# Turning the hidden layer of a feed-forward block on TensorE instead of on VectorE and GpSimd

## The chip, the cores and the metric

The kernel runs on one core of a Trainium2 chip. The metric is the device time of one execution in microseconds (us). Before the change three executions took 1162.4, 1163.68 and 1162.79 us; the median is 1162.79 us.

## The reference

Two blocks of two layers each work on one sequence of 256 tokens, 1024 wide, in float32. Each of the four layers is a mixer (a gated convolution with pooling; attention with forget gates and a conformer convolution; twice dilated attention with gated linear attention) and a gated feed-forward part. Only the feed-forward part is touched here:

```python
def swiglu(x, w_in, w_out):            # layers 0 and 1
    h = x @ w_in
    return (jax.nn.silu(h[..., :D_FF]) * h[..., D_FF:]) @ w_out

def swiglu_2(h, w_gate, w_up, w_down): # layers 2 and 3
    return (jax.nn.silu(h @ w_gate) * (h @ w_up)) @ w_down
```

The hidden width D_FF is 2816.

## The kernel before, in words

**Three passes.** Every big product keeps float32 precision with rounded operands: each operand is split into a high part (rounded to TensorE's float32r) and a low part (what the rounding left). A product is then three matmuls into one PSUM bank: high by high (L578), high by low (L579), low by high (L580), each 128x128 by 128x512.

**Units.** Weights come in units of 128 x 1024 numbers. SyncE's queue loads a unit into one of 12 slots (two DMAs), ScalarE makes its high part (L1178), VectorE its low part (L1579), TensorE uses it in 12 matmuls and signals `w_used`, which frees the slot.

**The feed-forward part.** Stage C makes the hidden layer in 11 chunks of 256 hidden columns (gate and up side by side in a bank of 512). A chunk takes 4 units, so 48 matmuls: for each of the two token tiles t = 0, 1 there are 24. `first_chunks` does chunks 0 and 1 tile by tile (tile 0 of both, then tile 1 of both); the chunks 2 to 10 run in a hardware loop over `joint_chunk`, three chunks to a pass, and use each unit for both tiles. When a tile of a chunk is complete, ScalarE computes silu of the gate half from PSUM (`silu_part`, L1480), VectorE multiplies it by the up half (`glu_part`, L2078) into `glu`, with tokens on the partitions. Stage D (`down`) multiplies the hidden layer by the down weights in 22 units; for that the hidden layer has to stand with hidden columns on the partitions, in `h_hi` and `h_lo`. Each chunk therefore has to be turned.

**How it is turned.** Per chunk: VectorE transposes 32x32 squares of `glu` into `turned` (`glu_turn`, two instructions), GpSimd moves these squares to their final partitions in 16 copies (`move`, L2214) into `moved`, ScalarE makes the high part from `moved` (`ffn_split`, L1487) and VectorE the low part (L2093). The split of chunk c stands on ScalarE and VectorE two chunks later, before the silu and the product of chunk c + 2.

**What sets the order.** Nothing is scheduled by a planner: each engine has its own instruction stream, in the order of the code, and semaphores hold the streams together. `glu_done` counts products, `h_turned`, `h_moved`, `h_high`, `h_low` count the steps of a turned chunk. In stage C the banks 0, 2, 6, 7, 1 and 3 hold chunks. Bank 4 (`tb[:, 0]`) serves the transposes of x at the start of the stage and is free after that.

Of the kernel before, what the change touches and what calls it, by code (L numbers as in the profile page):

```python
# [12 lines left out]
P = 128  # L13
# [150 lines left out]
def blocks_kernel(nc, a, out):  # L164
    ctx = ExitStack()
    with ctx:
# [35 lines left out]

        silu, at_s = place("silu", [P, 2, NT, FC], F32)
        glu, _ = place("glu", [P, 2, NT, FC], F32)


        turned, _ = place("turned", [P, LOOP, 4, 2, NT, 32], F32)
        moved, _ = place("moved", [P, LOOP, 4, 2 * NT, 32], F32)
        assert top[0] <= nc.SBUF_PARTITION_SIZE_BYTES, top[0]


# [151 lines left out]
        acc_done, last_half = sem("acc_done"), sem("last_half")  # L363
        a_out = sem("a_out")
        silu_done, glu_done = sem("silu_done"), sem("glu_done")
        h_turned, h_moved, h_high, h_low = stage("h_turned", NC), stage("h_moved", NC), stage("h_high", NC), stage("h_low", NC)
        bounds = list(range(NB))
        x_turned, x_high, x_low = (stage(n, 4, bounds) for n in ("x_turned", "x_high", "x_low"))
        acc_read = stage("acc_read", NT, bounds)
# [203 lines left out]
        def _(pe):  # L573
# [126 lines left out]
            def down(l):  # L700


                joint = KF - KD

                pe.wait_ge(glu_done, glu_at(l, NC - 2, 1))
                for k in range(joint):
                    if k % 2 == 0:
                        pe.wait_ge(h_low.sem, h_low.at(l, k // 2))
                    rows_unit(Unit(U_D[l] + k), h_hi[:, k, :], h_lo[:, k, :], k == 0, False, (0, 1)).then_inc(w_used, 1)
                final = l + 1 == len(LAYERS)  # L710
                for t in range(NT - final):
                    for k in range(joint, KF):
                        if t == 0 and k % 2 == 0:
                            pe.wait_ge(h_low.sem, h_low.at(l, k // 2))
                        if t == 1 and k == joint + turn_after(2 * l + 1) and l + 1 < len(LAYERS):
                            turn_x(2 * l + 2, 0)
                        mm = rows_unit(Unit(U_D[l] + k), h_hi[:, k, :], h_lo[:, k, :], False, k == KF - 1, (t,))
                        if t == 1:
                            mm.then_inc(w_used, 1)
                        elif k == KF - 1:  # L720
                            mm.then_inc(acc_done, 1)

                if final:
                    for h in range(2):
                        for k in range(joint, KF):
                            mm = rows_unit(Unit(U_D[l] + k), h_hi[:, k, :], h_lo[:, k, :], False, k == KF - 1, (1,), (h,))
                            if h:
                                mm.then_inc(w_used, 1)
                        if h == 0:
                            mm.then_inc(last_half, 1)  # L730
# [384 lines left out]
                    turn_tile(y_part(l, first + t)[2], src[:, t, :], y_turned)  # L1115


            for l in every:
                hook = {"even": even_hook, "odd": odd_hook, "hyb": hyb_hook(l)}[LAYERS[l]]

                def free_in(c, t):
                    if c >= 2:
                        pe.wait_ge(a_out, out_at(l, c - 2, t))
                    elif l > 0:
                        pe.wait_ge(acc_read.sem, acc_read.at(2 * l - 1, t))

                if l == 0:
                    first_rows(hook)
                else:
                    first_chunks(l, "A", U_A[l], IN_BANK, free_in, hook)  # L1130
                for c in range(1 if l == 0 else 2, NA[l]):
                    joint_chunk([Unit(U_A[l] + 4 * c + q) for q in range(4)], c, IN_BANK[c % 2], free_in, hook)
                if LAYERS[l] == "even":
                    even_rest()
                elif LAYERS[l] == "odd":
                    odd_rest()
                else:
                    hyb_rest(l)

                def free_ffn(c, t):  # L1140
                    if isinstance(c, int):
                        pe.wait_ge(acc_read.sem, acc_read.at(2 * l, t))
                    else:

                        pe.wait_ge(glu_done, c * 2 + (2 * NC * l + t - 3))

                first_chunks(l, "C", U_C[l], FFN_BANK, free_ffn, lambda c, q: None)
                with pe.Fori(0, (NC - 2) // LOOP) as j:
                    for r in range(LOOP):
                        units = [Unit(U_C[l] + 4 * (2 + r) + q, j) for q in range(4)]  # L1150
                        joint_chunk(units, j * LOOP + (2 + r), FFN_BANK[(2 + r) % LOOP], free_ffn, lambda c, q: None)

                down(l)

        @block.scalar
        def _(act):
# [322 lines left out]
                    act.wait_ge(glu_done, c * 2 + (2 * NC * l + t - 1))  # L1479
                nc.scalar.activation(silu[:, FFN_BUF[r], t, :], ps[:, FFN_BANK[r][t], 0:FC], ACT.Silu).then_inc(silu_done, 1)  # L1480

            def ffn_split(l, c, r):

                act.wait_ge(h_moved.sem, c + h_moved.at(l, 0))
                dst = h_hi[:, :, :].rearrange("p (c b) (t a j) -> p c (b t) a j", b=2, t=NT, a=4)[:, c, :, :, :]
                src = moved[:, r, :, :, :].rearrange("p a f j -> p f a j")
                nc.scalar.activation(dst, src, ACT.Copy).then_inc(h_high.sem, 1)  # L1487


            first_split(0, 0)  # L1490
# [11 lines left out]
            for l in every:  # L1502
# [42 lines left out]
                silu_part(l, 1, 1, 0)  # L1545
                silu_part(l, 0, 0, 1)
                feed(U_C[l] + 4 + N_W)
                silu_part(l, 1, 1, 1)
                feed(U_C[l] + 8 + N_W)
                load_rows(2 * l + 1)  # L1550
# [3 lines left out]
                with act.Fori(0, (NC - 2) // LOOP) as j:  # L1554
                    for r in range(LOOP):
                        c = j * LOOP + (2 + r)
                        ffn_split(l, j * LOOP + r, r)
                        for t in range(NT):
                            silu_part(l, c, (2 + r) % LOOP, t)
                        for q in range(4):  # L1560
                            high(Unit(U_C[l] + 4 * (2 + r) + N_W + q, j))
                fed[0] += 4 * (NC - 2)
                ffn_split(l, NC - 2, (NC - 2) % LOOP)
                feed(U_D[l] + 14)
                ffn_split(l, NC - 1, (NC - 1) % LOOP)
                feed(U_D[l] + KF - KD + N_W)
                after_boundary(2 * l + 1, U_D[l] + KF)

# [2 lines left out]
        def _(dve):  # L1571
# [506 lines left out]
                V.tensor_tensor(glu[:, FFN_BUF[r], t, :], silu[:, FFN_BUF[r], t, :], ps[:, FFN_BANK[r][t], FC:2 * FC],  # L2078
                                ALU.mult).then_inc(glu_done, 1)

            def glu_turn(l, c, r, t):

                dve.wait_ge(glu_done, glu_at(l, c, t))
                ins = V.transpose(turned[:, r, :, :, t, :].rearrange("p q b j -> p b q j"), glu[:, FFN_BUF[r], t, :])  # L2084
                if t:
                    ins.then_inc(h_turned.sem, 1)

            def ffn_split(l, c, r):
                dve.wait_ge(h_high.sem, c + h_high.at(l, 0))
                hi, lo = (u[:, :, :].rearrange("p (c b) (t a j) -> p c (b t) a j", b=2, t=NT, a=4)[:, c, :, :, :]  # L2090
                          for u in (h_hi, h_lo))
                src = moved[:, r, :, :, :].rearrange("p a f j -> p f a j")
                V.tensor_tensor(lo, src, hi.bitcast(F32), ALU.subtract).then_inc(h_low.sem, 1)  # L2093

            V.memset(nbuf[:, 0:P + SEQ], 0.0).then_inc(blank_set, 1)
            first_split(0, 0)
# [11 lines left out]
            for l in every:  # L2108
# [22 lines left out]
                after_boundary(2 * l, U_C[l])  # L2131
                glu_part(l, 0, 0, 0)
                x_split(2 * l + 1, 1)
                glu_turn(l, 0, 0, 0)
                feed(U_C[l] + N_W)
                glu_part(l, 1, 1, 0)
                glu_part(l, 0, 0, 1)
                glu_turn(l, 1, 1, 0)
                glu_turn(l, 0, 0, 1)
                feed(U_C[l] + 4 + N_W)  # L2140
                glu_part(l, 1, 1, 1)
                glu_turn(l, 1, 1, 1)
                feed(U_C[l] + 8 + N_W)
                with dve.Fori(0, (NC - 2) // LOOP) as j:
                    for r in range(LOOP):
                        ffn_split(l, j * LOOP + r, r)
                        for t in range(NT):
                            glu_part(l, j * LOOP + (2 + r), (2 + r) % LOOP, t)
                        for t in range(NT):
                            glu_turn(l, j * LOOP + (2 + r), (2 + r) % LOOP, t)  # L2150
                        for q in range(4):
                            low(Unit(U_C[l] + 4 * (2 + r) + N_W + q, j))
                fed[0] += 4 * (NC - 2)
                ffn_split(l, NC - 2, (NC - 2) % LOOP)
                feed(U_D[l] + 14)
                ffn_split(l, NC - 1, (NC - 1) % LOOP)
                feed(U_D[l] + KF - KD + N_W)
                after_boundary(2 * l + 1, U_D[l] + KF)

# [2 lines left out]
        def _(pool):  # L2162
# [38 lines left out]
                        pool.wait_ge(spread2.sem, spread2.at(k, t))  # L2201
                        root(rstd2[:, one], ssq2[:, one], 1.0 / D, RMS_EPS, scaled2, 1)

            def move(l, c):

                r = c % LOOP
                pool.wait_ge(h_turned.sem, h_turned.at(l, c))
                if c >= LOOP:
                    pool.wait_ge(h_low.sem, h_low.at(l, c - LOOP))
                elif l > 0:  # L2210
                    pool.wait_ge(h_low.sem, h_low.at(l - 1, NC - 1))
                for part in range(4):
                    for q in range(4):
                        ins = nc.gpsimd.tensor_copy(  # L2214
                            moved[32 * q:32 * (q + 1), r, part, :, :].rearrange("p f j -> p (f j)"),
                            turned[32 * part:32 * (part + 1), r, q, :, :, :].rearrange("p b t j -> p (b t j)"))
                ins.then_inc(h_moved.sem, 1)

            for l in every:
                if LAYERS[l] == "odd":  # L2220
                    for t in range(NT):
# [7 lines left out]
                        pool.wait_ge(a_spread.sem, a_spread.at(l, t))  # L2229
                        root(a_rstd[:, t:t + 1], a_ssq[:, t:t + 1], 1.0 / HALF, RMS_EPS, a_scaled, 1)  # L2230
                boundary(2 * l)
                for c in range(NC):
                    move(l, c)
                boundary(2 * l + 1)


# [23 lines left out]
```

## Time and profile before

| | us |
|---|---|
| median of three runs | 1162.79 |
| the profiled execution, its own time | 1162.4 |
| its span, first to last instruction | 1160.5 |
| TensorE busy (matmuls) | 1148.3 |
| VectorE busy | 791.3 |
| ScalarE busy | 601.5 |
| GpSimd busy | 432.6 |

The time of an execution is 1.9 us longer than its span. "Busy" adds up the durations that the profiler records; for matmuls these overlap, since the next one starts before the last has drained, so what a matmul costs is read from the distance of two starts and not from its duration.

### The profile page before, as it was taken

The page shows a single profiled execution, that of the slowest core. Times are in us where ns is not written, and L with a number is a line of the kernel's source. Part 1 is how long each engine was busy: PE and PEld are TensorE (multiplying, and loading weights), DVE is VectorE, ACT ScalarE, POOL GpSimd, SP SyncE. Part 2 cuts the span into 40 slices and gives each one's busy share as a digit, 9 for nine tenths or more (in the row PEclk, how much of TensorE's full clock was granted, in tenths as well). Part 3 has the DMA queues.
Part 4 walks back from the last instruction along what each step waited for, and adds up shares of the span by engine and source line. Part 5 has one row for each costly group of instructions (what it writes and reads, how often), then busy time and mean ns, then how long its engine had stood idle before and what let it go on. Part 6 is the DMA issues. An engine that isn't in the chain of part 4 may idle for free.

```text
span 1160.5 us, 19434 instructions
## 1 busy us (share of the span) xinstructions
PE 1148.3 (99%) x6746; PEld 939.6 (81%) x6746; DVE 791.3 (68%) x1149; ACT 601.5 (52%) x896; POOL 432.6 (37%) x786
## 2 busy tenths in 40 slices
PE   9999999999999999999999999999999999999997
PEld 7887888888868888888778888888887778888886
DVE  5698766548897876654778777666466877865741
ACT  5555544425964554452556666445356666554530
POOL 0205878300001587830100119786010011788710
PEclk9999999999999999999999999999999999999999
DMA  9755765645734676654575168666548414866640
GB/s 336 246 167 188 256 189 193 197 147 179 255 93 145 203 236 195 198 190 155 165 237 157 33 194 271 197 192 192 163 148 272 163 56 145 263 191 198 193 152 36
DMA packets 161098, 214.30 MB, mean 185 GB/s; under 512 B 13137, under 2 KB 104953, under 8 KB 161024
## 3 DMA queue, kind: packets, MB, share of 16 engines
q1 hardware_dynamic: 155840, 201.52, 54.5%
q10 hardware_dynamic: 4896, 11.58, 3.0%
q8 instruction: 44, 0.72, 0.2%
q0 software_dynamic: 288, 0.23, 0.1%
q14 instruction: 30, 0.25, 0.1%
HBM read 212.22 MB, written 1.06 MB: 184 GB/s over the span
## 4 chain that ended last, share of the span: by engine, by line
PE 49%; DVE 2%; issue 0%; ACT 0%; POOL 0%; POOLq 0%; DVEq 0%; ACTq 0%
PE ps L578 15%; PE ps L580 14%; PE ps L579 14%; DVE w_lo L1579 1%; PE ps L950 1%; PE ps L746 1%; PE ps L1033 1%; PE ps L1008 1%; PE ps L754 0%; PE ps L980 0%; PE ps L761 0%; PE ps L1000 0%; PE ps L997 0%; DVE nbuf L1899 0%; PE ps L979 0%
## 5 line engine op out<-in xcount | busy, mean ns | idle before, releaser
L1579 DVE TENSOR_TENSOR w_lo<-raw,w_hi 128x1024 fp32r<-128x1024 f32 x377 | 454.6, 1245 | 96.8 <-ACT w_hi L1178 95.4
L1178 ACT ACTIVATE w_hi<-raw 128x1024 fp32r<-128x1024 f32 x377 | 382.2, 1056 | 127.3 <-DMA raw<-w_down 27.4
L2214 POOL COPY moved<-turned 32x128 f32<-32x128 f32 x704 | 386.0, 548 | 122.0 <-DVE turned L2084 93.8
L578 PE MATMUL ps<-w_hi,a_hi 128*128 128x512 f32 x1039 | 409.2, 394 | 2.1 <-DVE w_lo L1579 1.0
L580 PE MATMUL ps<-w_hi,a_lo 128*128 128x512 f32 x1039 | 404.8, 390 | 0.0
L579 PE MATMUL ps<-w_lo,a_hi 128*128 128x512 f32 x1039 | 404.5, 389 | 0.0
L578 PEld LDWEIGHTS ps<-w_hi,a_hi 128*128 128x128 f32 x1039 | 195.0, 188 | 44.7 <-DVE w_lo L1579 2.1
L580 PEld LDWEIGHTS ps<-w_hi,a_lo 128*128 128x128 f32 x1039 | 195.0, 188 | 40.9
L579 PEld LDWEIGHTS ps<-w_lo,a_hi 128*128 128x128 f32 x1039 | 195.2, 188 | 39.4
L578 PE MATMUL ps<-w_hi,h_hi 128*128 128x512 f32 x480 | 188.2, 392 | 0.5 <-DVE h_lo L2069 0.4
L580 PE MATMUL ps<-w_hi,h_lo 128*128 128x512 f32 x480 | 186.9, 389 | 0.0
L579 PE MATMUL ps<-w_lo,h_hi 128*128 128x512 f32 x480 | 186.8, 389 | 0.0
L2184 POOL TENSOR_SCALAR stat<-stat 128x1 f32<-128x1 f32 (+1 forms) x26 | 14.7, 566 | 425.5 <-ACT nbuf L1402 158.5
L1480 ACT ACTIVATE silu<-ps 128x256 f32<-128x256 f32 x88 | 33.8, 384 | 175.7 <-PE ps L580 175.4
L2078 DVE TENSOR_TENSOR glu<-silu,ps 128x256 f32<-128x256 f32 x88 | 36.9, 419 | 118.8 <-ACT silu L1480 118.8
L578 PEld LDWEIGHTS ps<-w_hi,h_hi 128*128 128x128 f32 x480 | 90.1, 188 | 20.0 <-DVE h_lo L2069 0.9
L580 PEld LDWEIGHTS ps<-w_hi,h_lo 128*128 128x128 f32 x480 | 90.1, 188 | 18.7
L579 PEld LDWEIGHTS ps<-w_lo,h_hi 128*128 128x128 f32 x480 | 90.2, 188 | 18.3
L2197 POOL TENSOR_SCALAR stat<-stat 128x1 f32<-128x1 f32 x8 | 2.4, 303 | 126.9 <-ACT squares L1225 126.9
L2093 DVE TENSOR_TENSOR h_lo<-moved,h_hi 128x512 f32 (+1 forms) x44 | 33.3, 756 | 16.5 <-ACT h_hi L1487 16.5
L1188 ACT ACTIVATE a_hi<-ps 128x512 fp32r<-128x512 f32 x28 | 15.3, 596 | 47.2 <-PE ps L746 47.1
L1487 ACT ACTIVATE h_hi<-moved 128x512 f32 (+1 forms) x44 | 27.2, 619 | 22.4 <-POOL moved L2214 22.4
(225 smaller groups left out, 726.8 us busy)
## 6 DMA issues: line engine op xcount, KB each, us to landing
raw<-ffn_w_in SPq DMA_DIRECT2D x176, 256.0 KB, 3.3
raw<-w_in SPq DMA_DIRECT2D x96, 256.0 KB, 3.8
raw<-ffn_w_out SPq DMA_DIRECT2D x88, 256.0 KB, 2.8
raw<-w_gate SPq DMA_DIRECT2D x88, 256.0 KB, 2.9
raw<-w_up SPq DMA_DIRECT2D x88, 256.0 KB, 3.1
raw<-w_down SPq DMA_DIRECT2D x88, 256.0 KB, 2.8
raw<-od_w_in SPq DMA_DIRECT2D x40, 256.0 KB, 3.7
raw<-ev_w_in SPq DMA_DIRECT2D x32, 256.0 KB, 6.3
```

Of the source, the lines that this page charges most:

```text
L578: nc.tensor.matmul(ps[:, bank, :], hi, wh, start=first, stop=False)
L579: nc.tensor.matmul(ps[:, bank, :], hi, wl, start=False, stop=False)
L580: return nc.tensor.matmul(ps[:, bank, :], lo, wh, start=False, stop=last)
L1178: nc.scalar.activation(w_hi[:, v.slot, :], raw[:, v.slot, :], ACT.Copy).then_inc(w_high, 1)
L1188: nc.scalar.activation(a_hi[:, 4 * h:4 * h + 4, P * t:P * (t + 1)], tb[:, h, :].rearrange("p (b n) -> p b n", b=4), ACT.Copy).then_inc(x_h ...
L1480: nc.scalar.activation(silu[:, FFN_BUF[r], t, :], ps[:, FFN_BANK[r][t], 0:FC], ACT.Silu).then_inc(silu_done, 1)
L1487: nc.scalar.activation(dst, src, ACT.Copy).then_inc(h_high.sem, 1)
L1579: V.tensor_tensor(w_lo[:, v.slot, :], raw[:, v.slot, :], w_hi[:, v.slot, :].bitcast(F32), ALU.subtract).then_inc(w_low, 1)
L2078: V.tensor_tensor(glu[:, FFN_BUF[r], t, :], silu[:, FFN_BUF[r], t, :], ps[:, FFN_BANK[r][t], FC:2 * FC], ALU.mult).then_inc(glu_done, 1)
L2093: V.tensor_tensor(lo, src, hi.bitcast(F32), ALU.subtract).then_inc(h_low.sem, 1)
L2184: chain.step(nc.gpsimd.tensor_scalar(dst, src, scale, eps, ALU.mult, ALU.add))
L2214: ins = nc.gpsimd.tensor_copy(moved[32 * q:32 * (q + 1), r, part, :, :].rearrange("p f j -> p (f j)"), turned[32 * part:32 * (part + 1), r ...
```

## The change

The two VectorE transposes and the 16 GpSimd copies of each chunk are taken out, with their buffers. In their place TensorE turns a chunk with four 128x128 transposes into PSUM bank 4 (`turn_ffn`), and ScalarE and VectorE read the split's source from that bank. TensorE does it in the middle of the next chunk, after that chunk's second unit (for chunk 0: after the second unit of tile 1 of chunk 1; for chunk 10: after the second unit of stage D). `turn_ffn` waits for the chunk's products and for the low part of the chunk before, which frees bank 4. The split of chunk c now stands one chunk later instead of two, and in stage D both remaining splits become one.

```diff
+            def turn_ffn(l, c, buf):
+                pe.wait_ge(glu_done, glu_at(l, c, 1))
+                if not isinstance(c, int) or c > 0:
+                    pe.wait_ge(h_low.sem, c + h_low.at(l, 0) - 1)
+                for b in range(2):
+                    for t in range(NT):
+                        tr = nc.tensor.transpose(tb[:, 0, SEQ * b + P * t:SEQ * b + P * (t + 1)],
+                                                 glu[:, buf, t, P * b:P * (b + 1)], ident)
+                tr.then_inc(h_turned.sem, 1)
...
-                first_chunks(l, "C", U_C[l], FFN_BANK, free_ffn, lambda c, q: None)
+                first_chunks(l, "C", U_C[l], FFN_BANK, free_ffn, lambda c, q: turn_ffn(l, 0, 0) if (c, q) == (1, 1) else None)
...
-                        joint_chunk(units, j * LOOP + (2 + r), FFN_BANK[(2 + r) % LOOP], free_ffn, lambda c, q: None)
+                        before = FFN_BUF[(1 + r) % LOOP]
+                        joint_chunk(units, j * LOOP + (2 + r), FFN_BANK[(2 + r) % LOOP], free_ffn,
+                                    lambda c, q: turn_ffn(l, j * LOOP + (1 + r), before) if q == 1 else None)
...
# stage D, TensorE
                 for k in range(joint):
+                    if k == 2:
+                        turn_ffn(l, NC - 1, FFN_BUF[(NC - 1) % LOOP])
...
# ScalarE
-            def ffn_split(l, c, r):
-                act.wait_ge(h_moved.sem, c + h_moved.at(l, 0))
-                dst = h_hi[:, :, :].rearrange("p (c b) (t a j) -> p c (b t) a j", b=2, t=NT, a=4)[:, c, :, :, :]
-                src = moved[:, r, :, :, :].rearrange("p a f j -> p f a j")
-                nc.scalar.activation(dst, src, ACT.Copy).then_inc(h_high.sem, 1)
+            def ffn_split(l, c):
+                act.wait_ge(h_turned.sem, c + h_turned.at(l, 0))
+                dst = h_hi[:, :, :].rearrange("p (c b) n -> p c b n", b=2)[:, c, :, :]
+                nc.scalar.activation(dst, blocks(0), ACT.Copy).then_inc(h_high.sem, 1)
...
                 silu_part(l, 0, 0, 1)
                 feed(U_C[l] + 4 + N_W)
+                ffn_split(l, 0)
                 silu_part(l, 1, 1, 1)
...
-                        ffn_split(l, j * LOOP + r, r)
+                        ffn_split(l, j * LOOP + (1 + r))
...
# VectorE: glu_turn and its eight calls are gone, ffn_split reads blocks(0)
...
# GpSimd: move and the loop over its calls are gone
```

TensorE's stream in the loop of stage C, the boundary between the second and the third unit of a chunk, before (L578 to L580 are the three passes, L605 is register arithmetic for the wait on a unit):

```order
L580 MATMUL ps<-w_hi,a_lo 128x512
L605 REGISTER_ALU
L578 MATMUL ps<-w_hi,a_hi 128x512 [waits w_low]
L579 MATMUL ps<-w_lo,a_hi 128x512
L580 MATMUL ps<-w_hi,a_lo 128x512
```

The same boundary after the change (the lines of the passes are L574 to L576 now; L1124 is the transpose):

```order
L576 MATMUL ps<-w_hi,a_lo 128x512
L1118 ISA
L1124 MATMUL ps<-const,glu 128x128 [waits h_low,glu_done]
L1124 MATMUL ps<-const,glu 128x128 x3
L601 REGISTER_ALU
L574 MATMUL ps<-w_hi,a_hi 128x512 [waits w_low]
L575 MATMUL ps<-w_lo,a_hi 128x512
L576 MATMUL ps<-w_hi,a_lo 128x512
```

Four transposes, one register instruction and a wait for two semaphores stand between two units that followed each other directly; nothing is taken out of this stream.

VectorE's stream in the same loop, one chunk, before:

```order
L2093 ISA [waits h_high]
L2093 TENSOR_TENSOR h_lo<-moved,h_hi 128x512
L2074 ISA
L2078 TENSOR_TENSOR glu<-silu,ps 128x256 [waits h_turned,silu_done]
L2074 REGISTER_ALU
L2078 TENSOR_TENSOR glu<-silu,ps 128x256 [waits h_turned,silu_done]
L2084 STREAM_TRANSPOSE turned<-glu 128x2x4x32 [waits glu_done] x2
L1578 REGISTER_ALU
L1579 TENSOR_TENSOR w_lo<-raw,w_hi 128x1024 [waits w_high]
```

And after (L2087 is the product, L2093 the low part, L1588 a unit's low part):

```order
L2091 REGISTER_ALU
L2093 ISA [waits h_high]
L2093 TENSOR_TENSOR h_lo<-ps,h_hi 128x512
L2083 ISA
L2087 TENSOR_TENSOR glu<-silu,ps 128x256 [waits h_turned,silu_done]
L2083 REGISTER_ALU
L2087 TENSOR_TENSOR glu<-silu,ps 128x256 [waits h_turned,silu_done]
L1587 REGISTER_ALU
L1588 TENSOR_TENSOR w_lo<-raw,w_hi 128x1024 [waits w_high]
```

The two transposes are gone, the split reads PSUM (`ps`) instead of `moved`, and it is that of the chunk just before.

## Rows read from the trace of the kernel before

**Rows 1.** The page: busy time, TensorE's slices, its granted clock; last the chain.

```profile
PE 1148.3 (99%) x6746; PEld 939.6 (81%) x6746; DVE 791.3 (68%) x1149; ACT 601.5 (52%) x896; POOL 432.6 (37%) x786
PE   9999999999999999999999999999999999999997
PEclk9999999999999999999999999999999999999999
...
PE 49%; DVE 2%; issue 0%; ACT 0%; POOL 0%; POOLq 0%; DVEq 0%; ACTq 0%
```

**Rows 2.** Waits of TensorE: us in total, times, longest; first and last of nine.

```profile
PE ps L616 <- DVE nbuf L2095: 1.3, 1, 1.3
...
PE ps L578 <- DVE w_lo L1590: 0.3, 1, 0.3
```

**Rows 3.** Windows of stages C and D: us, busy (x instructions) by engine, PEclk, DMA.

```profile
120.00:200.00 80.00, 80.00 (x355) 66.24 (x354) 53.05 (x67) 40.05 (x53) 66.18 (x122) 1.00 0.66 206
208.00:256.00 48.00, 48.00 (x213) 39.74 (x212) 23.70 (x24) 16.71 (x17) 8.51 (x15) 1.00 0.50 155
```

**Rows 4.** Timeline of TensorE around eight transposes, stage B: start, duration, instruction.

```profile
79.92 0.40 PE L580 MATMUL ps<-w_hi,h_lo 128*128 128x512 f32 x1
80.16 1.04 PE L746 MATMUL ps<-const,x 128*128 128x128 f32 x8
80.95 0.48 PE L578 MATMUL ps<-w_hi,h_hi 128*128 128x512 f32 x1
...
82.17 0.39 PE L580 MATMUL ps<-w_hi,h_lo 128*128 128x512 f32 x1
```

**Rows 5.** Timeline of TensorE around four transposes, stage A of layer 1.

```profile
292.90 0.39 PE L580 MATMUL ps<-w_hi,a_lo 128*128 128x512 f32 x1
293.13 0.60 PE L754 MATMUL ps<-const,o_d 128*128 128x128 f32 x4
293.49 0.48 PE L578 MATMUL ps<-w_hi,a_hi 128*128 128x512 f32 x1
...
294.73 0.39 PE L580 MATMUL ps<-w_hi,a_lo 128*128 128x512 f32 x1
```

**Rows 6.** Lines of TensorE by form: count, busy us, mean ns, idle before.

```profile
L578 PE MATMUL ps<-w_hi,a_hi 128*128 128x512 f32 x1039 | 409.2, 394 | 2.1 <-DVE w_lo L1579 1.0 <-DVE a_lo L1597 0.8 <-DVE w_lo L1590 0.3
L746 PE MATMUL ps<-const,x 128*128 128x128 f32 x48 | 6.2, 272 | 0.0
```

**Rows 7.** Lines by form: what goes, and what reads another source.

```profile
L2214 POOL COPY moved<-turned 32x128 f32<-32x128 f32 x704 | 386.0, 548 | 122.0 <-DVE turned L2084 93.8
L2084 DVE STREAM_TRANSPOSE turned<-glu 128x256 f32<-128x256 f32 x88 | 34.1, 422 | 0.1
L2093 DVE TENSOR_TENSOR h_lo<-moved,h_hi 128x512 f32 x36 | 27.4, 762 | 8.0 <-ACT h_hi L1487 8.0
L1487 ACT ACTIVATE h_hi<-moved 128x512 f32 x36 | 22.2, 618 | 11.4 <-POOL moved L2214 11.4
L1604 DVE TENSOR_TENSOR a_lo<-ps,a_hi 128x512 fp32r<-128x512 f32 x28 | 18.1, 686 | 12.5 <-ACT a_hi L1188 12.5
L1188 ACT ACTIVATE a_hi<-ps 128x512 fp32r<-128x512 f32 x28 | 15.3, 596 | 47.2 <-PE ps L746 47.1
```

**Rows 8.** Timeline of layer 0, tile 1: chunk 1 starts, product of chunk 0, third unit starts.

```profile
100.81 0.39 PE L578 MATMUL ps<-w_hi,a_hi 128*128 128x512 f32 x1
101.43 0.42 DVE L2078 TENSOR_TENSOR glu<-silu,ps 128x256 f32<-128x256 f32 x1 [1.15 <-ACT silu L1480]
103.53 0.39 PE L578 MATMUL ps<-w_hi,a_hi 128*128 128x512 f32 x1
```

**Rows 9.** Timeline of layer 1: chunk 2 starts, product of chunk 1, third unit starts.

```profile
395.05 0.39 PE L578 MATMUL ps<-w_hi,a_hi 128*128 128x512 f32 x1
396.81 1.23 DVE L1579 TENSOR_TENSOR w_lo<-raw,w_hi 128x1024 fp32r<-128x1024 f32 x1 [0.52 <-ACT w_hi L1178]
397.95 0.41 DVE L2078 TENSOR_TENSOR glu<-silu,ps 128x256 f32<-128x256 f32 x1
400.49 0.39 PE L578 MATMUL ps<-w_hi,a_hi 128*128 128x512 f32 x1
```

**Rows 10.** Timeline of layer 1 in the loop: a chunk starts, product, splits, third unit.

```profile
427.69 0.39 PE L578 MATMUL ps<-w_hi,a_hi 128*128 128x512 f32 x1
428.38 0.42 DVE L2078 TENSOR_TENSOR glu<-silu,ps 128x256 f32<-128x256 f32 x1 [0.83 <-ACT silu L1480]
432.59 0.62 ACT L1487 ACTIVATE h_hi<-moved 128x512 f32 x1
433.13 0.39 PE L578 MATMUL ps<-w_hi,a_hi 128*128 128x512 f32 x1
437.50 0.39 ACT L1480 ACTIVATE silu<-ps 128x256 f32<-128x256 f32 x1 [4.29 <-PE ps L580]
```

More of the change, by code:

```diff
@@ L204, in blocks_kernel @@
         glu, _ = place("glu", [P, 2, NT, FC], F32)
-        turned, _ = place("turned", [P, LOOP, 4, 2, NT, 32], F32)
-        moved, _ = place("moved", [P, LOOP, 4, 2 * NT, 32], F32)
         assert top[0] <= nc.SBUF_PARTITION_SIZE_BYTES, top[0]
@@ L365, in blocks_kernel @@
         silu_done, glu_done = sem("silu_done"), sem("glu_done")
-        h_turned, h_moved, h_high, h_low = stage("h_turned", NC), stage("h_moved", NC), stage("h_high", NC), stage("h_low", NC)
+        h_turned, h_high, h_low = stage("h_turned", NC), stage("h_high", NC), stage("h_low", NC)
         bounds = list(range(NB))
@@ L1562, in _ @@
                 fed[0] += 4 * (NC - 2)
-                ffn_split(l, NC - 2, (NC - 2) % LOOP)
-                feed(U_D[l] + 14)
-                ffn_split(l, NC - 1, (NC - 1) % LOOP)
+                ffn_split(l, NC - 1)
                 feed(U_D[l] + KF - KD + N_W)
@@ L2079, in glu_part, with ffn_split @@
                                 ALU.mult).then_inc(glu_done, 1)
[L2081 to L2088, printed above, removed]
+            def ffn_split(l, c):
                 dve.wait_ge(h_high.sem, c + h_high.at(l, 0))
[L2090 to L2093, printed above, removed]
+                hi, lo = (u[:, :, :].rearrange("p (c b) n -> p c b n", b=2)[:, c, :, :] for u in (h_hi, h_lo))
+                V.tensor_tensor(lo, blocks(0), hi.bitcast(F32), ALU.subtract).then_inc(h_low.sem, 1)
             V.memset(nbuf[:, 0:P + SEQ], 0.0).then_inc(blank_set, 1)
@@ L2133, in _ @@
                 x_split(2 * l + 1, 1)
-                glu_turn(l, 0, 0, 0)
                 feed(U_C[l] + N_W)
@@ L2137, in _ @@
                 glu_part(l, 0, 0, 1)
-                glu_turn(l, 1, 1, 0)
-                glu_turn(l, 0, 0, 1)
                 feed(U_C[l] + 4 + N_W)
+                ffn_split(l, 0)
                 glu_part(l, 1, 1, 1)
-                glu_turn(l, 1, 1, 1)
                 feed(U_C[l] + 8 + N_W)
@@ L2145, in _ @@
                     for r in range(LOOP):
-                        ffn_split(l, j * LOOP + r, r)
+                        ffn_split(l, j * LOOP + (1 + r))
                         for t in range(NT):
                             glu_part(l, j * LOOP + (2 + r), (2 + r) % LOOP, t)
-                        for t in range(NT):
-                            glu_turn(l, j * LOOP + (2 + r), (2 + r) % LOOP, t)
                         for q in range(4):
@@ L2153, in _ @@
                 fed[0] += 4 * (NC - 2)
-                ffn_split(l, NC - 2, (NC - 2) % LOOP)
-                feed(U_D[l] + 14)
-                ffn_split(l, NC - 1, (NC - 1) % LOOP)
+                ffn_split(l, NC - 1)
                 feed(U_D[l] + KF - KD + N_W)
@@ L2202, in boundary @@
                         root(rstd2[:, one], ssq2[:, one], 1.0 / D, RMS_EPS, scaled2, 1)
[L2204 to L2217, printed above, removed]
             for l in every:
@@ L2231, in _ @@
                 boundary(2 * l)
-                for c in range(NC):
-                    move(l, c)
                 boundary(2 * l + 1)
```

## The prediction

> **What bounds the kernel now.** I read the page's busy line first, then TensorE's slices, then its waits. TensorE is busy 99% of the span, in 39 of 40 slices nine tenths or more, at a granted clock of nine tenths or more throughout, and the chain that ended last spends 49% of the span on TensorE and 2% on the next engine [rows 1]. The waits close the question: the engine waits in only nine places, the largest 1.3 us, the smallest 0.3 us [rows 2], so at most 9 x 1.3 = 11.7 us in all. VectorE (68%), ScalarE (52%) and GpSimd (37%) all run beside it [rows 1]. The kernel is one stream of matmuls, and what is added to that stream is paid in full unless it fills a wait.
>
> The price in a dense stream is the distance of starts, not the recorded duration. In the loop of stage C two units, 24 matmuls, run from 427.69 to 433.13 [rows 10]: 5.44 / 24 = 0.2267 us each, though each is recorded with 0.39.
>
> **The change, part by part.**
>
> *Removed: the copies and VectorE's transposes.* 704 copies on GpSimd with 386.0 us, 88 transposes on VectorE with 34.1 us [rows 7]. Neither engine holds TensorE in stage C: none of this is on the path, and I count it at 0. What it frees is idle time. An upper limit for a gain is that all waits of TensorE vanish, 11.7 us; but the waits that the views name are at the start of the kernel and at low parts of weights [rows 2], not at the hidden layer, so I take 0 here.
>
> *Added: four transposes per chunk on TensorE.* 4 layers x 11 chunks = 44 groups. The price of a group is read where the same operation (128x128 float32, identity as one operand) already stands in a full stream. Four transposes: the matmul ahead starts at 292.90, the sixth behind at 294.73. That is 1.83 us for six matmul distances and the group; 1.83 - 6 x 0.2267 = 0.47 us [rows 5]. Eight transposes in the same way: 82.17 - 79.92 = 2.25, less 1.36 = 0.89 us [rows 4]. So four more cost 0.42, or 0.105 us each, and 0.05 is a fixed toll at the change of kind, seen in the longer first matmul behind (0.48 instead of 0.39 [rows 5]). Value: 44 x 0.47 = 20.7 us. Lower end: no toll, 44 x 0.42 = 18.5 us. Upper end: the whole recorded time of a group of four, 0.60 [rows 5], if nothing of it overlaps: 44 x 0.60 = 26.4 us.
>
> Here a rule of the Trainium skill can be set against the rows. "TensorE: Matmul & The Clock Gate", Part 4 on PE-mode transpose, gives about 275 ns for a transpose in one kernel's context; by it 176 transposes would be 48.4 us. The recorded mean here agrees with it (272 ns [rows 6]), but it is a duration, and the starts in rows 4 are 0.1 us apart. The same page's section on the back-to-back gap gives about 81 ns for a pair of weight load and 128-column matmul, an estimate of 14.3 us for 176; the trace says 0.105 us, and the trace is used.
>
> *Added: the waits in front of each group, and a register instruction.* Behind the waiting transpose stands the whole rest of TensorE's stream, so a late product would cost directly. In the loop, the product of tile 1 ends at 428.80, the transposes come due at 433.13 [rows 10]: 4.3 us to spare. Chunk 1: the product ends at 398.36, due at 400.49 [rows 9]: 2.1 us. The new order puts the split of chunk 0 (0.69 us at the price of the same operation from PSUM [rows 7]) ahead of this product on VectorE, and takes two transposes (2 x 0.42 [rows 7]) away; about even. Chunk 0: the product ends at 101.85, due at 103.53 [rows 8]: 1.7 us, the tightest. Bank 4 is free long before, since high and low part take 0.596 + 0.686 = 1.3 us after a turn [rows 7] and the next turn comes a chunk, 10.9 us, later. Cost 0; the bound above is in the rivals. The register instruction goes through TensorE's sequencer; the 24 matmuls of rows 10 have one of its kind between their units and still average 0.2267; 0.
>
> *Moved: the splits.* They come one chunk earlier than before. ScalarE: the high part took 618 ns from SBUF and should take 596 from PSUM; VectorE 762 and 686 [rows 7]. On ScalarE the split now waits for TensorE's transposes, about 5.9 us into a chunk, and behind it in the queue stand the next silu and four high parts of weights. It would end about 6.5 us into the chunk that starts at 427.69, so near 434.2, and the silu behind it is wanted at 437.50 [rows 10]: 3.3 us to spare, where ScalarE sat idle for 4.29. VectorE's low part is about 0.7 us later still, with the same cover. In stage D the last split waits for the turn after the second unit, 5.4 us in, and delays the feeding of weights by about that; these weights are wanted twelve units of 2.7 us later. Needed by stage D itself: the last chunk's blocks only at its units 20 and 21. Cost 0. SyncE's queue follows `w_used` and slows with TensorE; per us it has less to load.
>
> *Sum.* Profiled execution: span 1160.5 + 20.7 = 1181.2, its own time 1162.4 + 20.7 = 1183.1. The median of the runs is 0.4 above the profiled execution: 1183.5 us.
>
> **The rivals.**
>
> *The transposes cost what is recorded.* 176 x 0.272 [rows 6] = 47.9 us, so 1210.7. For it: a float32 transpose that switches kinds in the middle of a chunk, beside two waits, might not overlap. Against it: in rows 4 eight of them and the toll took 0.89, not 2.2. The page named above would have it so.
>
> *The products come late.* On VectorE a unit's low part can stand ahead of the product (1.23 us [rows 9]), and a pair of late weights makes it 2.5. At the first two turns of each layer, 8 places, with 1.7 us to spare [rows 8] that is 0.8 us each: 6.4 us, so 1189.9. For it: near the start of stage C the queues are fullest. Against it: the product of chunk 0 was in time in the trace with two transposes of VectorE around it that are now gone.
>
> *Faster: the traffic was slowing the matmuls.* The granted clock is 1.00 in stage C [rows 3], the level of 2.4 GHz; 512 columns are then 0.2133 us, the stream goes at 0.2267, 0.0134 more. If GpSimd's copies and VectorE's transposes cause this, the 4 x 11 x 48 = 2112 matmuls of stage C win up to 28.3 us: 1183.5 - 28.3 = 1155.2. It decides from a gain of 20.7 / 2112 = 0.0098 per matmul, a distance of 0.2169 or less. Against it: with GpSimd busy 66.18 of 80 us there are 355 matmul records, 4.44 to the us; with GpSimd busy 8.51 of 48 us there are 213, 4.44 to the us [rows 3]. The stream does not feel GpSimd. For it only that VectorE and ScalarE are busy in both.
>
> *The price per group at its upper end*, 26.4 us, gives 1189.2; it belongs to the forecast's own spread.
>
> **How the numbers follow.** Forecast 0.86, transposes at recorded time 0.03, late products 0.06, faster 0.04, and 0.01 for a gain and a loss that happen to cancel. Predicted time 1183.5. The forecast's bounds are 1181.3 (18.5 us) and 1189.2 (26.4 us), and late products reach 1189.9; a few waits that shrink would take a microsecond or two off. I give 1180 to 1190. Outside lie the slow and the fast rival, and combinations. Within 0.2% (2.3 us, about what a measurement of this kernel can tell from no change) I see no case but the cancelling one: 0.01. Faster 0.04, slower 0.95.
>
> **What would show it.** The matmul distance in stage C stays 0.2267, in the windows 4.44 records to the us outside the groups. 176 transposes appear, 44 groups; from the matmul ahead to the sixth behind a group 1.83 us. TensorE's waits do not name `glu`. ScalarE's split waits for TensorE for some tenths of a us up to 1.5 and no longer for GpSimd; GpSimd's busy time falls by about 386, VectorE's by about 34 and a little for the splits. A chunk of stage C takes 11.35 us instead of 10.88. It would be wrong if a chunk took 10.9 or less (then the transposes are hidden or the stream got faster) or over 11.6 (then a wait or a full-length transpose is paid), or if the granted clock fell below 1.00 in stage C.

## The result and the profile after

The changed kernel takes 1182.72 us (median of four runs, 1182.58 to 1182.89) against 1162.8 us (1162.4 to 1163.68): 1.0169 times the time of before, 95% interval 1.0154 to 1.0183. It is 19.9 us slower. The span of the profiled execution grows from 1160.5 to 1180.6 us, by 20.1 us. The prediction was 1183.5 us, in a range of 1180 to 1190.

The busy line of the page of after and its slices, which answer to [rows 1]:

```profile
span 1180.6 us, 19059 instructions
...
PE 1168.7 (99%) x6922; PEld 956.9 (81%) x6922; DVE 755.0 (64%) x1061; ACT 602.3 (51%) x896; POOL 46.5 (4%) x82
...
PE   9999999999999999999999999999999999999998
...
PEclk9999999999999999999999999999999999999999
```

GpSimd went from 432.6 to 46.5 us and VectorE from 791.3 to 755.0. TensorE went from 1148.3 to 1168.7 with 176 more matmuls, at 99% of the span as before. The share of the busiest engine did not move; the span moved with it.

TensorE's waits of after (engine and line, whom it waited for: us in total, times, longest), which answer to [rows 2]; first and last of nine:

```profile
PE ps L612 <- DVE nbuf L2095: 1.3, 1, 1.3
...
PE ps L574 <- DVE w_lo L1599: 0.3, 1, 0.3
```

There are nine again, with the same names and the same times as before, and none names `glu`: TensorE never has to wait at the added waits.

The timeline of TensorE in the loop of layer 1, after the change: a chunk starts, 24 matmuls, a group of four transposes, the matmuls behind it. It answers to [rows 5, 10].

```profile
411.75 0.39 PE L574 MATMUL ps<-w_hi,a_hi 128*128 128x512 f32 x1
...
416.96 0.39 PE L576 MATMUL ps<-w_hi,a_lo 128*128 128x512 f32 x1
417.19 0.60 PE L1124 MATMUL ps<-const,glu 128*128 128x128 f32 x4
417.54 0.47 PE L574 MATMUL ps<-w_hi,a_hi 128*128 128x512 f32 x1
...
418.77 0.40 PE L576 MATMUL ps<-w_hi,a_lo 128*128 128x512 f32 x1
```

From 411.75 to 417.19 stand 24 matmuls, 0.2267 us each: the stream is exactly as fast as before, with GpSimd silent. From the matmul ahead of the group (416.96) to the one behind it (417.54) is 0.58 instead of 0.227, and the next distance is 0.31 instead of 0.227. Taken up to the sixth matmul behind (418.77), as in [rows 5], the group costs 0.46 us; taken up to the twelfth, behind which nothing more is added, 0.47. All 44 groups do, within 0.01 us: 44 x 0.466 = 20.5. The span grew by 20.1, because stretches without a group came out 0.4 us shorter in this execution, among them 0.25 us ahead of the first group.

The two groups of lines that changed their source, which answer to [rows 7], and the new one, which answers to [rows 6] (count, busy us, mean ns, idle before):

```profile
L2093 DVE TENSOR_TENSOR h_lo<-ps,h_hi 128x512 f32 (+1 forms) x44 | 30.4, 690 | 21.2 <-ACT h_hi L1497 21.1
L1497 ACT ACTIVATE h_hi<-ps 128x512 f32 (+1 forms) x44 | 26.2, 595 | 43.2 <-PE ps L1124 41.5
L1124 PE MATMUL ps<-const,glu 128*128 128x128 f32 x176 | 26.3, 272 | 0.0
```

The splits are a little shorter than in [rows 7] (595 and 690 ns). ScalarE now waits 41.5 us for the transposes, in 33 places of at most 1.5 us; VectorE waits for ScalarE's part in turn, 21.1 us, and TensorE for neither. The transposes are recorded with 272 ns each, 47.9 us if they were added up, and cost about 20.

### The profile page after: what moved, and what is told of

The parts are those of the page before. It is cut to its first block, busy times and chain, and to the rows that moved or that the text cites. A ratio compares the mean times of both kernels' runs of the same rounds, so it can differ in the third digit from the quotient of the medians.

```text
span 1180.6 us, 19059 instructions
## 1 busy us (share of the span) xinstructions
PE 1168.7 (99%) x6922; PEld 956.9 (81%) x6922; DVE 755.0 (64%) x1061; ACT 602.3 (51%) x896; POOL 46.5 (4%) x82
## 4 chain that ended last, share of the span: by engine, by line
PE 49%; DVE 2%; issue 0%; ACT 0%; POOL 0%; POOLq 0%; DVEq 0%; ACTq 0%
PE ps L574 15%; PE ps L576 14%; PE ps L575 14%; PE ps L1124 1%; DVE w_lo L1588 1%; PE ps L948 1%; PE ps L744 1%; PE ps L1031 1%; PE ps L1006 1%; PE ps L752 0%; PE ps L978 0%; PE ps L759 0%; PE ps L998 0%; PE ps L995 0%; DVE nbuf L1908 0%
## 5 line engine op out<-in xcount | busy, mean ns | idle before, releaser
L1588 DVE TENSOR_TENSOR w_lo<-raw,w_hi 128x1024 fp32r<-128x1024 f32 x377 | 446.0, 1222 | 136.0 <-ACT w_hi L1190 133.0
L574 PE MATMUL ps<-w_hi,a_hi 128*128 128x512 f32 x1039 | 413.5, 398 | 2.1 <-DVE w_lo L1588 1.0
L576 PE MATMUL ps<-w_hi,a_lo 128*128 128x512 f32 x1039 | 405.7, 390 | 0.0
L574 PEld LDWEIGHTS ps<-w_hi,a_hi 128*128 128x128 f32 x1039 | 195.2, 188 | 43.5 <-DVE w_lo L1588 2.1
L576 PEld LDWEIGHTS ps<-w_hi,a_lo 128*128 128x128 f32 x1039 | 195.1, 188 | 41.6
L574 PE MATMUL ps<-w_hi,h_hi 128*128 128x512 f32 x480 | 188.8, 393 | 0.5 <-DVE h_lo L2078 0.4
L576 PE MATMUL ps<-w_hi,h_lo 128*128 128x512 f32 x480 | 187.1, 390 | 0.0
L2087 DVE TENSOR_TENSOR glu<-silu,ps 128x256 f32<-128x256 f32 x88 | 37.0, 420 | 132.5 <-ACT silu L1492 132.4
L574 PEld LDWEIGHTS ps<-w_hi,h_hi 128*128 128x128 f32 x480 | 90.2, 188 | 19.6 <-DVE h_lo L2078 0.9
L576 PEld LDWEIGHTS ps<-w_hi,h_lo 128*128 128x128 f32 x480 | 90.1, 188 | 18.8
L1497 ACT ACTIVATE h_hi<-ps 128x512 f32 (+1 forms) x44 | 26.2, 595 | 43.2 <-PE ps L1124 41.5
L2093 DVE TENSOR_TENSOR h_lo<-ps,h_hi 128x512 f32 (+1 forms) x44 | 30.4, 690 | 21.2 <-ACT h_hi L1497 21.1
L1398 ACT ACTIVATE g_e<-g_z 128x512 f32<-128x512 f32 x16 | 10.1, 632 | 31.9 <-DVE g_z L1954 31.8
L1124 PE MATMUL ps<-const,glu 128*128 128x128 f32 x176 | 26.3, 272 | 0.0
```

The lines of the kernel that those rows point to most:

```text
L574: nc.tensor.matmul(ps[:, bank, :], hi, wh, start=first, stop=False)
L576: return nc.tensor.matmul(ps[:, bank, :], lo, wh, start=False, stop=last)
L1124: tr = nc.tensor.transpose(tb[:, 0, SEQ * b + P * t:SEQ * b + P * (t + 1)], glu[:, buf, t, P * b:P * (b + 1)], ident)
L1497: nc.scalar.activation(dst, blocks(0), ACT.Copy).then_inc(h_high.sem, 1)
L1588: V.tensor_tensor(w_lo[:, v.slot, :], raw[:, v.slot, :], w_hi[:, v.slot, :].bitcast(F32), ALU.subtract).then_inc(w_low, 1)
L2093: V.tensor_tensor(lo, blocks(0), hi.bitcast(F32), ALU.subtract).then_inc(h_low.sem, 1)
```

## The experiments

Seven kernels, each timed beside the kernel before. That kernel's median was 1162.8 us in the result, 1162.47 beside the groups of two and eight and the two halves of the change, 1162.12 beside the other three; so a difference from the changed kernel's 1182.72 us is good to about 0.7 us, and the ratios don't have this error. Theory A is that of the prediction: TensorE's stream sets the time, a transpose in it costs its distance of starts (0.105 us) and each change of kind a small toll, and what other engines do costs nothing as long as nothing comes late.

### The slope: two and eight transposes to a group

```diff
# two
-                for b in range(2):
+                for b in range(1):
...
# eight
                     for t in range(NT):
-                        tr = nc.tensor.transpose(tb[:, 0, SEQ * b + P * t:SEQ * b + P * (t + 1)],
-                                                 glu[:, buf, t, P * b:P * (b + 1)], ident)
+                        for _ in range(2):
+                            tr = nc.tensor.transpose(tb[:, 0, SEQ * b + P * t:SEQ * b + P * (t + 1)],
+                                                     glu[:, buf, t, P * b:P * (b + 1)], ident)
```

> The changed kernel with two of the four transposes in each of the 44 groups (only the first block of 128 hidden columns of a chunk is turned, so the second block keeps stale data: that part is left out). Theory A, a group is a slope of 0.105 us for each transpose and a toll of 0.05 for the change of kind: a group falls from 0.46 to 0.25, the time by 44 x 0.21 = 9.2 us, to 1173.5. Theory B, the cost is mostly a fixed one per interruption of the stream (the wait and the register instruction included) and not the transposes: the time stays within 3 us of 1182.7. Theory C, each transpose costs its recorded 272 ns: 88 x 0.272 = 24 us less, 1158.7, faster than before.

Measured: 1173.99 us (1173.83 to 1174.33), 8.7 us below the changed kernel; ratio to before 1.0098 (1.0081 to 1.0115).

> The changed kernel with each transpose issued twice, eight to a group; the result is the same. Theory A, slope 0.105 and toll 0.05: 44 x 4 x 0.105 = 18.5 us more, 1201.2, and a group of eight at 0.88 to 0.89, as the eight of the kernel before. Theory B, fixed cost: near 1183. Theory C, recorded duration: 176 x 0.272 = 47.9 more, 1230.6.

Measured: 1201.63 us (1201.57 to 1201.9), 18.9 us above the changed kernel; ratio to before 1.0335 (1.0318 to 1.0353).

The timeline of TensorE around a group of two, and around a group of eight, of these two kernels:

```profile
103.14 0.39 PE L576 MATMUL ps<-w_hi,a_lo 128*128 128x512 f32 x1
103.37 0.38 PE L1124 MATMUL ps<-const,glu 128*128 128x128 f32 x2
103.50 0.48 PE L574 MATMUL ps<-w_hi,a_hi 128*128 128x512 f32 x1
```

```profile
102.93 0.39 PE L576 MATMUL ps<-w_hi,a_lo 128*128 128x512 f32 x1
103.16 1.03 PE L1125 MATMUL ps<-const,glu 128*128 128x128 f32 x8
103.95 0.48 PE L574 MATMUL ps<-w_hi,a_hi 128*128 128x512 f32 x1
```

The first matmul behind starts 0.13 us after the first of two transposes and 0.79 after the first of eight: six more take 0.66, 0.11 each. Taken up to the twelfth matmul behind, groups of two, four and eight cost 0.27, 0.47 and 0.91 us, so six more cost 0.63, 0.105 each. Fixed cost (theory B) and recorded duration (theory C: 1158.7 and 1230.6) are both out. The toll is small: subtracting 0.105 for each transpose leaves 0.06, 0.04 and 0.06, near the 0.05 of theory A. It is only seen whole when enough matmuls behind the group are counted: up to the sixth, a group of two costs 0.25, and up to the twelfth 0.27.

### The toll: pairs instead of fours

```diff
-                                    lambda c, q: turn_ffn(l, j * LOOP + (1 + r), before) if q == 1 else None)
+                                    lambda c, q: turn_ffn(l, j * LOOP + (1 + r), before, q - 1) if q in (1, 2) else None)
```

(`turn_ffn` takes the block b as an argument and turns that block alone; chunk 0 and stage D likewise.)

> The changed kernel with each group cut in two: the two transposes of the first 128 hidden columns behind the second unit of the next chunk, the other two behind the third. Same work, 88 changes of kind instead of 44. Theory A, a toll of 0.05 us for each change: 44 x 0.05 = 2.2 us more, 1184.9. Theory B, no toll (0.46 is 4 x 0.115): 1182.7, the same. Theory C, most of the 0.46 is a toll: up to 44 x 0.4 = 17 us more, 1200.

Measured: 1185.85 us (1185.65 to 1186.14), 3.1 us above the changed kernel; ratio to before 1.0204 (1.0187 to 1.0221). Theory A had the sign and order: each of the 44 added interruptions costs 0.07 us rather than 0.05. The records agree. From the start of stage C to the end of stage D the stream of one layer is 5.97 us longer than before with 22 pairs and 5.13 us longer with 11 groups of four, 0.08 for each of the 11 interruptions more. Theory C is out.

### The other half of the change: TensorE's part alone, and the copies alone

TensorE's part beside everything of before:

```diff
# the kernel before
...
+                tr.then_inc(spare_turned.sem, 1)
...
# VectorE, glu_part
                     dve.wait_ge(h_turned.sem, c + (h_turned.at(l, 0) - 1))
+                    dve.wait_ge(spare_turned.sem, c + (spare_turned.at(l, 0) - 1))
```

(`turn_ffn` and its calls are those of the changed kernel, without the wait for the low part; nothing reads the result. VectorE's next product waits for it, as it overwrites `glu`.)

> The kernel before, with all its copies on GpSimd and its transposes on VectorE at work, and the 176 transposes of TensorE added beside them at the same places, their result in bank 4 unused. Theory A, TensorE's stream alone sets the time and the rest of the change is worth nothing: 1162.8 + 20.0 = 1182.8, the same as the changed kernel within 0.5 us. Theory B, what was taken off GpSimd and VectorE did win something and the transposes cost more than 20: above 1184, up to 1189 if a group costs 0.60.

Measured: 1182.86 us (1182.81 to 1183.04); ratio 1.0174 (1.0157 to 1.0191).

The copies taken away, nothing added:

```diff
-                for part in range(4):
-                    for q in range(4):
+                for part in range(4 if (l, c // LOOP) == (0, 0) else 1):
+                    for q in range(4 if (l, c // LOOP) == (0, 0) else 1):
```

> The kernel before with nearly all of GpSimd's copies left out: 16 for each of the first three chunks of layer 0, then one per chunk (the rest of the hidden layer is stale). No transposes on TensorE. Theory A, TensorE does not feel GpSimd's traffic and nothing waits for the copies: 1162.8, within 0.5 us. Theory B, the traffic slows the stream of matmuls: their distance in stage C falls from 0.2267 towards 0.2133 and the time by up to 28 us, to 1135.

Measured: 1162.03 us (1161.41 to 1163.03, ten runs) against 1162.47; ratio 0.9997 (0.9987 to 1.0006). No difference.

The busy line of the first, then the busy line of the second:

```profile
PE 1168.7 (99%) x6922; PEld 957.0 (81%) x6922; DVE 791.7 (67%) x1149; ACT 601.2 (51%) x896; POOL 432.9 (37%) x786
```

```profile
PE 1147.9 (99%) x6746; PEld 939.7 (81%) x6746; DVE 781.4 (67%) x1149; ACT 601.2 (52%) x896; POOL 122.6 (11%) x171
```

The window of stage C in the second, which answers to [rows 3], and its low part of the split, which answers to [rows 7]:

```profile
120.00:200.00 80.00, 80.00 (x355) 66.24 (x354) 51.44 (x67) 39.00 (x52) 19.39 (x29) 1.00 0.65 205
...
L2093 DVE TENSOR_TENSOR h_lo<-moved,h_hi 128x512 f32 x36 | 24.6, 684 | 2.4 <-ACT h_hi L1487 2.4
```

These two are the clean cut through the change. With 386 us of copies and 34 us of VectorE's transposes still running, the 176 transposes of TensorE give the changed kernel's time: 20.4 us more than the kernel before beside them, against 19.9. With 310 us of the copies gone and no transposes added, the time of before stays, and there are 355 matmuls in the 80 us of stage C, as in [rows 3], with GpSimd busy 19.39 us instead of 66.18. Counted from the start of stage C, each matmul of stages C and D starts where it did before, within 0.001 us, in every layer. So all of the 19.9 us is the addition, and the removal is worth nothing. The faster rival, traffic that slows the matmuls, would have shown in the second at up to 28 us; that VectorE's transposes, which still run in the second, cost nothing either follows from the first, where they run beside TensorE's and the changed kernel has none.

The second also shows why VectorE's part of the split got shorter. It took 762 ns in [rows 7], 690 in the changed kernel, and 684 here, where it still reads `moved` and most of the copies are gone. So it was the copies, and not the source, that made it longer.

### Where the waits begin to bite: one unit earlier

```diff
-                                    lambda c, q: turn_ffn(l, j * LOOP + (1 + r), before) if q == 1 else None)
+                                    lambda c, q: turn_ffn(l, j * LOOP + (1 + r), before) if q == 0 else None)
```

(chunk 0 and stage D likewise.)

> The changed kernel with every group one unit earlier, behind the first unit of the next chunk. In the trace of the changed kernel the product of tile 1 ends 1.04 to 1.11 us into the next chunk in the loop and at the start of stage D, 3.4, 3.8, 3.3 and 3.0 us in for chunk 1 of the four layers; the groups now come due at 2.72 us (1.36 for chunk 0, whose product ends 1.04 in). Theory A, a wait costs only what the product is late when the stream comes to it: 0.7 + 1.1 + 0.55 + 0.3 = 2.6 us more, some tenths for restarting, 1185.3 to 1186.3, and waits of TensorE that name glu, four in number. Theory B, a wait is met when TensorE's sequencer, which runs ahead of the array, gets to it, and holds the stream there: then the loop's groups lose time too, 0.3 us or more at each of 40 places, 1195 or more.

Measured: 1184.52 us (1183.84 to 1185.04), 1.8 us above the changed kernel; ratio to before 1.0193 (1.0176 to 1.021). TensorE's waits of this kernel, the first two of ten:

```profile
PE ps L612 <- DVE nbuf L2095: 1.3, 1, 1.3
PE ps L1124 <- DVE glu L2087: 1.1, 3, 0.5
```

One wait is new, met three times, at chunk 1 of the layers 1 to 3. The groups of the loop keep their 0.47. TensorE's sequencer is at their wait early: the register instruction right ahead of it runs at 116.68 us for a group that starts at 120.74, and the product ends at 119.05. Nothing is lost by it, so theory B is out. The three groups that wait cost 0.97, 0.93 and 1.23 us, 1.7 more than three others, which is nearly all of the difference. Theory A counted four late products and 2.6 us. It took the lateness of chunk 1's product from one trace, and that changes from run to run. On ScalarE and VectorE the product stands behind four parts of weights and the split of chunk 0, and the parts of the weights wait for their DMAs. ScalarE in layer 1, in the changed kernel and then in this one:

```profile
397.25 1.06 ACT L1190 ACTIVATE w_hi<-raw 128x1024 fp32r<-128x1024 f32 x1 [1.23 <-DMA raw<-ffn_w_in]
399.26 1.06 ACT L1190 ACTIVATE w_hi<-raw 128x1024 fp32r<-128x1024 f32 x1 [0.95 <-DMA raw<-ffn_w_in]
400.98 1.06 ACT L1190 ACTIVATE w_hi<-raw 128x1024 fp32r<-128x1024 f32 x1 [0.65 <-DMA raw<-ffn_w_in]
401.94 0.58 ACT L1497 ACTIVATE h_hi<-ps 128x512 fp32r<-128x512 f32 x1
```

```profile
396.97 1.06 ACT L1190 ACTIVATE w_hi<-raw 128x1024 fp32r<-128x1024 f32 x1 [0.72 <-DMA raw<-ffn_w_in]
399.07 1.06 ACT L1190 ACTIVATE w_hi<-raw 128x1024 fp32r<-128x1024 f32 x1 [1.04 <-DMA raw<-ffn_w_in]
400.42 1.06 ACT L1190 ACTIVATE w_hi<-raw 128x1024 fp32r<-128x1024 f32 x1 [0.28 <-DMA raw<-ffn_w_in]
401.38 0.58 ACT L1497 ACTIVATE h_hi<-ps 128x512 fp32r<-128x512 f32 x1
```

The waits for weights add up to 2.83 and 2.04 us, and the product ends 3.83 and 3.04 us into chunk 2: 0.79 us less of both. In layer 2 it is 0.28 us less of both. The split (`h_hi`) starts without idle time ahead of it in both, so that its turn came a unit earlier gained nothing here.

### And with no slack at all: the group at the start of the next chunk

```diff
                 for t in range(NT):
                     free_bank(c, t)
+                hook(c, -1)
                 for q, v in enumerate(units):
...
-                    if k == 2:
+                    if k == 0:
                         turn_ffn(l, NC - 1, FFN_BUF[(NC - 1) % LOOP])
...
-                                    lambda c, q: turn_ffn(l, j * LOOP + (1 + r), before) if q == 1 else None)
+                                    lambda c, q: turn_ffn(l, j * LOOP + (1 + r), before) if q == -1 else None)
```

> The changed kernel with the groups of chunks 1 to 10 right at the start of the next chunk (that of chunk 0 stays). The product is never there by then: it is late by 1.04 to 1.11 us at 36 places and by 3.4, 3.8, 3.3 and 3.0 at chunk 1. Theory A, each wait costs what the product is late: 36 x 1.08 + 13.5 = 52 us more and 0.1 to 0.15 us for each restart, 1239 to 1242. Theory B, part of it is given back later because the other engines get ahead in the meantime (waits of TensorE elsewhere shrink): at most 6 us less, 1233.

Measured: 1247.33 us (1244.5 to 1249.3), 64.6 us above the changed kernel; ratio to before 1.0732 (1.0713 to 1.0751). Both theories were too low: the expectation of 52 us of lateness and 4 to 6 of restarts misses some 5 to 8 us. This kernel also spreads more than the others, over 4.8 us; the traces and the sum below are of the execution with 1246.96. The first of TensorE's waits in this kernel:

```profile
PE ps L1125 <- DVE glu L2088: 50.8, 40, 3.7
```

All 40 wait, nothing is given back elsewhere. The timeline at chunk 1 of layer 1 in this kernel shows what was missed:

```profile
413.67 0.39 PE L576 MATMUL ps<-w_hi,a_lo 128*128 128x512 f32 x1
417.80 0.72 PE L1125 MATMUL ps<-const,glu 128*128 128x128 f32 x4 [3.74 <-DVE glu L2088]
418.21 0.74 PE L574 MATMUL ps<-w_hi,a_hi 128*128 128x512 f32 x1
...
420.88 0.63 PE L574 MATMUL ps<-w_hi,a_hi 128*128 128x512 f32 x1
421.30 0.57 PE L575 MATMUL ps<-w_lo,a_hi 128*128 128x512 f32 x1
421.71 0.39 PE L576 MATMUL ps<-w_hi,a_lo 128*128 128x512 f32 x1
```

And the windows ahead of the end of the wait, right behind it, and after that (us, busy by engine, granted clock, DMA):

```profile
413.00:417.80 4.80, 1.06 (x6) 0.56 (x4) 3.52 (x5) 4.12 (x6) 0.00 (x0) 1.00 1.07 373
417.90:421.30 3.40, 3.40 (x11) 2.73 (x12) 3.40 (x4) 2.35 (x3) 0.00 (x0) 0.55 0.22 75
421.70:426.00 4.30, 4.30 (x20) 3.54 (x19) 1.17 (x2) 0.30 (x1) 0.00 (x0) 1.00 0.74 268
```

Behind the 3.74 us of idling the granted clock is at 0.55 in the mean for 3.4 us, near half speed, the level of 1.2 GHz: the distance of matmuls is 0.43 instead of 0.227. Eight distances from 418.21 take 3.50 us; behind a group at the granted clock of 1.00 they take 1.92, so about 1.6 us are lost. The same happens at chunk 1 of the layers 2 and 3, after waits of 3.45 and 3.19 us; not in layer 0, where the wait was 2.82 us, nor at the 36 waits of 0.9 to 1.1 us. In sum the span's 64.6 us are 50.8 of recorded waits; 40 x 0.16 = 6.4, since a matmul's record (0.39) runs 0.16 longer than its distance (0.227) and hides that much of each wait; 3 x 1.6 = 4.9 behind the three waits that the clock fell after, restarts included; and 37 x 0.07 = 2.5 for the other restarts. The expectation had the lateness right, and its 0.1 to 0.15 us for each restart covers the time from the product's end to the transposes (0.06 in layer 0, 0.13 in the others). It left out the clock, and the 0.07 behind each group.

## Why the prediction was right, point by point

*TensorE is the bound and what is added to it is paid in full.* Right, shown by the transposes beside everything of before: 1182.86 us against 1182.72. A chunk of the loop takes 11.35 us (400.40 to 411.75), as forecast. The nine rows of waits hold twelve waits and add up to 5.9 us, well under the bound of 11.7.

*The removed work is worth 0.* Right, shown by the kernel without copies: ratio 0.9997.

*The price of a group, 0.47 us, 20.7 in sum.* The mechanism was right, the term was 0.6 us larger than the growth of the span: the groups cost 0.466 each, 20.5 in sum, and the span grew by 20.1. So 0.2 us of the miss are the price, a price read up to the sixth matmul, in rows where the group [rows 5] cost 0.01 more than those of stage C do; the other 0.4 are stretches without a group. The median moved by 19.9, since the profiled execution of before lay below its median by 0.4 and the prediction carried that over to the kernel after.

*Slope 0.105 and toll 0.05.* Right to 0.02 us: 0.105 by two against eight, and a toll of 0.04 to 0.06 by groups of two, four and eight; a group cut in two costs 0.07 to 0.08 more.

*Transposes at their recorded time.* Out: recorded mean 272 ns, cost 116 ns (20.5 us / 176), and 1201.63 us with twice as many. The figure of about 275 ns in the Trainium skill ("TensorE: Matmul & The Clock Gate", Part 4) is met by the record to 1%, and is not what a transpose adds to this stream. The 81 ns of the same page of the Trainium skill, in its section on the back-to-back gap, is below the 0.105 us measured here.

*The waits cost nothing, with 1.7 us and 2.1 us to spare at the tightest places.* Right: at chunk 0 1.7 us are left, at chunk 1 of the four layers 1.6 to 2.4, in the loop 4.3. In the trace of after the product of chunk 1 in layer 1 stands here, with the split of chunk 0 ahead of it, and the transposes behind:

```profile
400.40 0.39 PE L574 MATMUL ps<-w_hi,a_hi 128*128 128x512 f32 x1
403.21 0.68 DVE L2093 TENSOR_TENSOR h_lo<-ps,h_hi 128x512 fp32r<-128x512 f32 x1
403.81 0.41 DVE L2087 TENSOR_TENSOR glu<-silu,ps 128x256 f32<-128x256 f32 x1
405.84 0.60 PE L1124 MATMUL ps<-const,glu 128*128 128x128 f32 x4
```

The product ends at 404.22, 1.6 us ahead of the transposes, half a microsecond closer than before [rows 9]. "About even" for the split against the two removed transposes was wrong: the removed ones stood ahead of four low parts of weights, which wait for ScalarE, while the split stands right ahead of the product and holds it for 0.6 us (403.21 to 403.81). It took slack and no time. How much was left was partly luck, for the landing of the weights moves this product as well: in the traces of the changed kernel and of those with groups of two, eight and pairs it ends 2.2 to 3.8 us into chunk 2, and in the kernel without copies 4.3 once. The transposes come due at 5.4. One unit earlier it is late, and is paid.

*The price of the moved splits.* ScalarE's part took 597 ns, as predicted from a source in PSUM, and 616 from `moved` without the copies. VectorE's took 690 and was predicted at 686, but for the wrong reason: from `moved`, with most copies gone, it took 684. The size was right by luck, and nothing in the sum hangs on it.

*Register instruction, moved splits, stage D.* No trace of a cost: group prices are the same with and without the added register instruction (chunk 0 has none), the waits of the nine places are unchanged.

## What to carry to other kernels

When one engine is busy 99% and waits almost nowhere, moving work onto it costs that work and taking work off the others gains nothing, however large the number on their busy line: here 420 us of copies and transposes were worth nothing, and some 20 us of matmuls were paid in full. Price an addition by the distance of starts around the same operation in a full stream, not by its recorded duration, which overlaps, and count matmuls behind it until nothing more is added. And place a dependent step where its input has time to arrive: the same four transposes cost 0.47 us two units into a chunk and 1.6 to 1.8 us at its start. Where the input hangs on DMAs, one trace's margin is not the margin: look at it in several.

## What the runs showed of the hardware that was not expected

TensorE's granted clock fell to half, the level of 1.2 GHz, after waits of 3.19, 3.45 and 3.74 us in the middle of dense work (layers 3, 2 and 1 in the last experiment); it was still 1.00 in the window of the wait itself, and was back at 1.00 from 421.70 on in layer 1. A wait of 2.82 us, and waits of 1.1 us every 12.6 us, left it at 1.00.

VectorE's low parts of weights are a little faster when GpSimd is silent, 1222 ns in the mean against 1245 (377 instructions; 1227 with 310 us of the copies gone, 1243 with copies and TensorE's transposes). That is 9 us of VectorE's time and none of the kernel's. The low part of the split, which also had two inputs in SBUF, felt the copies more, 762 ns with them and 684 without.

TensorE's stream doesn't feel them at all: with 310 us of the copies gone its matmuls in stages C and D keep their starts within 0.001 us.
